# Output and feed-forward products as plain fp32 column tiles from unsplit weights, in a one-layer hybrid decoder step

**Profiler page.** The page is one execution under the profiler, slowest core; times in us unless marked ns, Lnnn a source line. Parts: engine busy times, 40 slices in busy tenths (PEclk is TensorE's granted clock), DMA queues, the critical chain, the costliest instruction groups (busy, mean ns, idle before and its releaser), DMA issues.

```text
span 838.6 us, 10134 instructions; the slowest of 8 cores (831.6 to 838.6 us)
## 1 busy us (share of the span) xinstructions
PE 801.9 (96%) x4334; PEld 577.9 (69%) x4334; DVE 515.7 (61%) x367; ACT 452.7 (54%) x383; POOL 49.1 (6%) x83
## 2 busy tenths in 40 slices
PE   4999999999999999999999999999999999999896
PEld 4999989888899778786656666666655555555463
DVE  4863352523343306246787888888787777777785
ACT  4832243324334207364668677767666666666575
POOL 0020000011000116201011000000000000000001
PEclk9999999999999999999999999999999999999998
DMA  9744255355533444799999999999999999999991
GB/s 272 265 160 151 91 180 219 141 181 172 179 93 127 152 142 164 244 300 244 313 332 317 343 349 341 330 340 346 345 335 338 342 344 340 328 343 344 344 321 58
DMA packets 34827, 215.32 MB, mean 257 GB/s; under 512 B 4989, under 2 KB 5038, under 8 KB 15694
## 3 DMA queue, kind: packets, MB, share of 16 engines
q1 hardware_dynamic: 31118, 199.83, 70.4%
q0 software_dynamic: 2368, 10.46, 4.5%
q10 hardware_dynamic: 1296, 4.39, 1.7%
HBM read 212.89 MB, written 1.78 MB: 256 GB/s over the span
## 4 chain that ended last, share of the span: by engine, by line
PE 64%; DMA 25%; ACT 3%; DVE 3%; POOL 2%; issue 1%; SPq 0%; DVEq 0%; ACTq 0%; POOLq 0%
PE psum L575 17%; PE psum L577 16%; PE psum L576 16%; DMA w_raw_high_place<-in_w_gate 9%; PE psum L634 8%; DMA w_raw_high_place<-in_w_up 6%; DMA w_raw_high_place<-in_w_down 6%; DVE w_lo L552 2%; DMA w_raw<-in_w 2%; ACT w_hi L547 2%; PE psum L596 2%; PE psum L823 1%; DVE w_lo_more L552 1%; PE psum L1081 1%; DMA w_raw<-in_w_kc 1%
## 5 line engine op out<-in xcount | busy, mean ns | idle before, releaser
L552 DVE TENSOR_TENSOR w_lo<-w_raw,w_hi 128x1536 fp32r<-128x1536 f32 (+4 forms) x76 | 137.9, 1820 | 151.0 <-ACT w_hi L547 150.7
L547 ACT ACTIVATE w_hi<-w_raw 128x1536 fp32r<-128x1536 f32 (+4 forms) x76 | 116.0, 1533 | 150.8 <-PE psum L577 69.4
L575 PE MATMUL psum<-w_hi,inputs_split 128*128 128x384 f32 (+4 forms) x432 | 149.6, 346 | 0.3 <-ACT general L1224 0.3
L576 PE MATMUL psum<-w_hi,inputs_split 128*128 128x384 f32 (+4 forms) x432 | 144.4, 334 | 0.0
L577 PE MATMUL psum<-w_lo,inputs_split 128*128 128x384 f32 (+4 forms) x432 | 144.3, 334 | 0.0
L575 PE MATMUL psum<-w_hi,mix_split 128*72 128x512 f32 x264 | 106.0, 402 | 4.2 <-DVE w_lo L552 2.6
L577 PE MATMUL psum<-w_lo,mix_split 128*72 128x512 f32 x264 | 104.3, 395 | 0.0
L576 PE MATMUL psum<-w_hi,mix_split 128*72 128x512 f32 x264 | 104.2, 395 | 0.0
L575 PEld LDWEIGHTS psum<-w_hi,inputs_split 128*128 128x128 f32 (+2 forms) x432 | 77.1, 179 | 21.2 <-issue 19.2
L576 PEld LDWEIGHTS psum<-w_hi,inputs_split 128*128 128x128 f32 (+2 forms) x432 | 77.3, 179 | 2.3 <-issue 0.2
L577 PEld LDWEIGHTS psum<-w_lo,inputs_split 128*128 128x128 f32 (+2 forms) x432 | 77.2, 179 | 2.2
(11 more groups left out here) (251 smaller groups left out, 1184.3 us busy)
## 6 DMA issues: line engine op xcount, KB each, us to landing
w_raw<-in_w SPq DMA_DIRECT2D x47, 768.0 KB, 6.0
w_raw<-in_w_gate SPq DMA_DIRECT2D x10, 1024.0 KB, 14.5
w_raw_low_place<-in_w_gate SPq DMA_DIRECT2D x9, 1024.0 KB, 20.5
w_raw_high_place<-in_w_up SPq DMA_DIRECT2D x9, 1024.0 KB, 21.4
w_raw_low_place<-in_w_up SPq DMA_DIRECT2D x9, 1024.0 KB, 23.3
w_raw_high_place<-in_w_down SPq DMA_DIRECT2D x9, 1024.0 KB, 25.8
w_raw_low_place<-in_w_down SPq DMA_DIRECT2D x9, 1024.0 KB, 26.0
w_raw_high_place<-in_w_gate SPq DMA_DIRECT2D x8, 1024.0 KB, 25.1
```

Of the source, the lines that this page charges most:

```text
L547: act.activation(w_hi[split_slot(i)][:, x], raw[raw_slot(i)][:, x], ACT.Copy).then_inc(whi_done, 1)
L552: dve.tensor_tensor(w_lo[split_slot(i)][:, x], raw[raw_slot(i)][:, x], w_hi[split_slot(i)][:, x].bitcast(F32), ALU.subtract).then_inc(wlo_ ...
L575: pe.matmul(out, a_hi_, b_hi_, start=first, stop=False, skip_group_check=True)
L576: pe.matmul(out, a_lo_, b_hi_, start=False, stop=False, skip_group_check=True)
```

**Starting point.**

| what | before |
|---|---|
| time, median | 838.84 us |
| profiled execution, own time | 840.45 us |
| its span (slowest core; all 831.6 to 838.6) | 838.6 us |
| PE busy | 801.9 us (96%) |
| PE weight loads | 577.9 us (69%) |
| VectorE busy | 515.7 us (61%) |
| ScalarE busy | 452.7 us (54%) |
| granted TensorE clock, all cores | 0.993 to 0.996 |
| read from HBM | 212.89 MB |
| GB/s in the slices from 440 to 800 us | 328 to 349 |

**Task.**

```
proj = rmsnorm(x) @ w_in            # 2048 -> queries, keys, values, pool inputs, GLA inputs
mix  = concat[attention | pooling mixer | gated linear attention]      # 2048 wide
x = x + mix @ w_o                                                      # 2048 x 2048
h2 = rmsnorm(x, norm2_g)
f = silu(h2 @ w_ffn_gate) * (h2 @ w_ffn_up)                            # 2048 -> 5632, twice
x = x + f @ w_ffn_down                                                 # 5632 -> 2048
y = rmsnorm(x, final_norm_g)
```

**Modification.** The chunks of `w_o`, `w_gate`, `w_up` and `w_down` are no longer split; TensorE reads the raw slot in plain fp32. The 64 prompt tokens fill half of the array's columns, so two 512-column blocks of the weights (or gate and up) are worked in the two column halves (`row_pair`, `gate_up_pairs`). The 8 decode tokens are worked apart, four blocks at a time in four column quarters (`row_quads`, `gate_up_quads`). x, h2's sums and y are laid out to match (two blocks of 512 columns on 64 + 64 partitions, decode in four groups of 32), and sums over both halves are made by small products with the constants `fold_two` and `fold_four`. The residual is added into the PSUM banks by a product with the identity. The places of the fp32r rings become raw slots: eighteen in turn. A slot is free when TensorE has used the chunk. Gate and up chunks alternate. At the start the sync engine issues seven of the nine loads of x, in between the first weights, and the table after them. The last chunk comes in two halves; each half of y is stored as it is scaled.

```diff
 def split_slot(i):
-    return (i + 2) % 3 if i < N_IN else (5, 4, 3)[(i - N_IN) % 3]
+    return (i + 2) % 3
...
+FIRST_SLOTS = (GATES, X0H, X0L, TAB, POOLM, X1H, X1L, X2H, X2L, 3, 4, 5, 6, 7, 8, 9, X3L, VALUES)
+SLOT_RING = (X0H, X0L, TAB, LATE, POOLM, X1H, X1L, X2H, X2L, 3, 4, 5, 6, 7, 8, 9, X3L, VALUES)
...
         def load(sp, i, halves=(0, 1)):
-            if b is not None:
+            b, slot = before(raw_slot, i), raw_slot(i)
+            if b is not None and b < N_IN:
                 sp.wait_ge(wlo_done, split_done(b))
...
+            elif b is not None:
+                sp.wait_ge(w_used, b + 1)
...
+        def row_pair(pe, i, b, src, first, last):
+            for s in range(2):
+                n = 2 * b + s
+                mm = pe.matmul(psum[OWN * s:OWN * s + OWN, b, :], src[:, 0:OWN], raw[raw_slot(i)][:, 512 * n:512 * n + 512],
+                               start=first, stop=last, skip_group_check=True)
+            return mm
+
+        def row_quads(pe, i, src, first, last):
+            for n in range(4):
+                mm = pe.matmul(psum[QUAD * n:QUAD * n + DEC, 2, :], src[:, OWN:MINE], raw[raw_slot(i)][:, 512 * n:512 * n + 512],
+                               start=first, stop=last, skip_group_check=True)
+            return mm
...
             sp.dma_start(gcol, gains).then_inc(gains_in, 16)
             load(sp, 0)
-            load(sp, 1)
-            load(sp, 2)
-            sp.wait_ge(x_in[6], 16)
+            for i in range(2, len(X_PIECES)):
+                a, b = X_PIECES[i]
+                sp.dma_start(x_st[:, a:b, :], xT_in[:, a:b, :]).then_inc(x_in[i], 16)
+                if i in (3, 5):
+                    load(sp, 1 if i == 3 else 2)
             sp.dma_start(tab, table).then_inc(consts_in, 16)
...
             def o_chunk(k):
-                pe.wait_ge(wlo_done, split_done(i))
-                s = split_slot(i)
-                for n in range(4):
-                    mm = three(pe, psum[0:MINE, n, :], mix_hi[:, k, :], mix_lo[:, k, :], w_hi[s][:, 512 * n:512 * n + 512],
-                               w_lo[s][:, 512 * n:512 * n + 512], k == 0, k == KT - 1)
+                pe.wait_ge(*arrived(i, 0))
+                src, first, last = mix[:, k, :], k == 0, k == KT - 1
+                if k % 2 == 0:
+                    row_pair(pe, i, 0, src, first, last)
+                    row_pair(pe, i, 1, src, first, last)
+                    row_quads(pe, i, src, first, last).then_inc(w_used, 1)
+                else:
...
+            def gate_up_pairs(j, q):
+                ig, iu = ffn_chunk("gate", j, q), ffn_chunk("up", j, q)
+                for k4 in range(4):
+                    k, cols = 4 * q + k4, slice(512 * k4, 512 * k4 + 512)
+                    for s, i in ((0, ig), (1, iu)):
+                        mm = pe.matmul(psum[OWN * s:OWN * s + OWN, 4 + 2 * (j % 2), :], h2[:, k, 0:OWN], raw[raw_slot(i)][:, cols],
+                                       start=k == 0, stop=k == KT - 1, skip_group_check=True)
+                return mm
...
+                    if last:
+                        row_pair(pe, i, 0, src, False, True).then_inc(down_bank, 1)
+                        pe.wait_ge(*arrived(i, 1))
+                        row_quads(pe, i, src, False, True).then_inc(down_bank, 1)
+                        row_pair(pe, i, 1, src, False, True).then_inc(w_used, 1)
...
         def _(act):
-            for i, (a, b) in enumerate(X_PIECES):
+            for i, (a, b) in enumerate(X_PIECES[0:2]):
                 act.dma_start(x_st[:, a:b, :], xT_in[:, a:b, :]).then_inc(x_in[i], 16)
```

More of the change, by code:

```diff
@@ L140, in core_table @@
         col("chunk_own")[r, r // CHUNK] = 1 / GATE_NORM
+    for r in range(P):
+        col("fold_two")[r, r % OWN::OWN] = 1
+        col("fold_four")[r, r % QUAD::QUAD] = 1
     for g in range(NPOOL):
@@ L195, in sem @@
             return ctx.enter_context(nc.semaphore(name))
-        raw_ring = sb("w_raw", [P, 3 * SLOT_IN])
-        hi_ring = sb("w_hi", [P, 3 * SLOT_IN], F32R)
-        lo_ring = sb("w_lo", [P, 3 * SLOT_IN], F32R)
+        with ExitStack() as early:
+            raw_ring = early.enter_context(nc.sbuf_tensor("w_raw", [P, 3 * SLOT_IN], F32))
+            w_hi, w_lo = [None] * 3, [None] * 3
+            for i in SPLIT_ORDER:
+                w_hi[i] = early.enter_context(nc.sbuf_tensor(f"w_hi{i}", [P, SLOT_IN], F32R))
+                w_lo[i] = early.enter_context(nc.sbuf_tensor(f"w_lo{i}", [P, SLOT_IN], F32R))
+        w_late = sb("w_whole", [P, 9 * SLOT_IN])
         tab = sb("tab", [P, TABLE_W])
@@ L311, in build @@
         wp = area(NPOOL, P, of=pool_mem)
-        x1 = area(D, base=0)
-        gf = area(D, base=4096)
-        h2 = area(KT, MINE)
+        x1 = area(2, 512, base=0)
+        x1_dec = area(512)
+        gf = area(2, 512, base=4096)
+        gf_dec = area(512)
+        h2 = area(KT, MINE, base=6144)
         sil = area(512)
         f_tok = area(512)
[L318 to L321, removed]
+        dec_gate = area(512)
+        dec_up = area(512)
+        dec_sil = area(512)
+        yt = area(2, 512)
+        y_dec = area(512)
+        squares = area(2, 512)
         consts_in = sem("consts_in")
@@ L339, in build @@
         rstd_done = sem("scales_done")
-        raw_in = [sem(f"raw_in{i}") for i in range(14)]
+        raw_in = [sem(f"raw_in{i}") for i in range(22)]
         first_in = [sem(f"first_in{n}") for n in range(2)]
@@ L506, in load @@
         def load(sp, i, halves=(0, 1)):
-            b = before(raw_slot, i)
-            if b is not None:
+            b, slot = before(raw_slot, i), raw_slot(i)
+            if b is not None and b < N_IN:
                 sp.wait_ge(wlo_done, split_done(b))
-                if b < N_IN and BLOCK_OF[b][0] in TILED:
+                if BLOCK_OF[b][0] in TILED:
                     sp.wait_ge(raw_used, raw_uses(b))
-            elif raw_slot(i) in (3, 4):
+            elif b is not None:
+                sp.wait_ge(w_used, b + 1)
+            elif slot in (3, 4, 5):
                 sp.wait_ge(raw_used, 4 * len(TILED))
[L518 to L521, removed]
+                sp.wait_ge(wlo_done, split_done(N_IN - 1))
+                if slot == 5:
+                    sp.wait_ge(w_used, N_IN - 2)
+            elif slot in (6, 7):
+                sp.wait_ge(w_used, N_IN - 1)
+            elif slot in (8, 9, X3L):
+                sp.wait_ge(w_used, N_IN)
+            elif slot in (X0H, X0L):
+                sp.wait_ge(w_used, AT["rc1", 0] + 1)
+            elif slot in (X1H, X1L):
+                sp.wait_ge(w_used, AT["rc1", 1] + 1)
+            elif slot in (X2H, X2L):
+                sp.wait_ge(w_used, AT["rc1", 2] + 1)
+            elif slot == LATE:
                 sp.wait_ge(st_out, 32)
                 sp.wait_ge(o_tr, 1)
-            elif raw_slot(i) == 10:
+            elif slot == TAB:
                 sp.wait_ge(pl_done, 2 * NPOOL)
-            elif raw_slot(i) == 11:
+            elif slot == VALUES:
                 sp.wait_ge(s_mm, 1)
-            elif raw_slot(i) == 13:
+            elif slot == GATES:
                 sp.wait_ge(z_mm, 5)
-            elif raw_slot(i) == 12:
+            elif slot == POOLM:
                 sp.wait_ge(pl_mm, 1)
@@ L555, in split_high @@
         def split_high(act, upto):
-            while act_at[0] <= min(upto, N_CHUNKS - 1):
+            while act_at[0] <= min(upto, N_IN - 1):
                 i = act_at[0]
                 act_at[0] += 1
-                b = before(split_slot, i) if i < N_IN or i >= N_IN + 3 else i - 3
+                b = before(split_slot, i)
                 if b is not None:
@@ L566, in split_low @@
         def split_low(dve, upto):
-            while dve_at[0] <= min(upto, N_CHUNKS - 1):
+            while dve_at[0] <= min(upto, N_IN - 1):
                 i = dve_at[0]
@@ new lines, in _ @@
+            pe.wait_ge(x1_done, 2)
+            block_turn(0, 6)
+            for m in range(4):
+                mm = pe.transpose(psum[:, 7, P * m:P * m + P], x1_dec[:, P * m:P * m + P], ident)
+            mm.then_inc(h2_tr, 1)
+            pe.wait_ge(x1_done, 3)
+            block_turn(1, 5)
+            block_kept(0)
+            block_kept(1)
+            pe.matmul(psum[:, 2, :], ident, x1_dec, start=True, stop=False, skip_group_check=True)
+            def gate_up_pairs(j, q):
[6 more added lines that the diff above has]
+                return mm
@@ new lines, in gate_up_quads @@
+            def gate_up_quads(j, q):
+                if j == 0 and q == 0:
+                    pe.wait_ge(n2, 3)
+                ig, iu = ffn_chunk("gate", j, q), ffn_chunk("up", j, q)
+                for h in range(2):
+                    for s, i in ((0, ig), (1, iu)):
+                        for e in range(2):
+                            k4, r0 = 2 * h + e, OWN * s + QUAD * e
+                            mm = pe.matmul(psum[r0:r0 + DEC, 5 + 2 * (j % 2), :], h2[:, 4 * q + k4, OWN:MINE],
```

(126 more changed lines are left out.)

338 lines of the change are left out of this document (120 added, 218 removed).

**After the run.** The edit hardly moved the run time (-0.28%).

The changed kernel takes 0.9972 of the time of before (95% interval 0.9960 to 0.9984): 2.4 us less, where 9.8 were forecast. The profiled execution took 837.7 us, its slowest core 835.9 (before 840.45 and 838.6).

A forecast was written before the change was run, and what follows sets the result against it. The prediction took the transfers to bound the kernel from 385 us on, leaving only the ends to gain: 838.8 - 7.5 (end) - 1 (closing) - 1.5 (start) = 829 us, with 818 to 842 us for 8 in 10.

The forecast's parts named there:

- likeliest class: Outcome class for the whole kernel's time: within 2% of before, given a chance of 0.69.
- The long middle stays at the speed of DMA: Last 148 weight chunks, from 385 us: a chunk arrives every 3.08 us, TensorE needs 2.6 to 2.9 us.
- Eighteen slots instead of eleven change little, since the queue is already full: Weight chunk slots in the long middle: more slots change little; no gain in the sum.
- PE should finish some 2.7 us after the last landing, 7.5 us gained: End of the products: without splits PE finishes near 823 us instead of after a last product starting at 830.20.
- The closing norm and stores 7 us instead of 8: After the last product: half the columns per operation, about 7 us instead of 8, 1 us gained.
- Earlier conversion at the start, 1 to 2 us: Start of the kernel: earlier conversion may give 1 to 2 us more, entered as 1.5.
- The way to the other side: Pairs and quads not overlapping, 1.08 us each: 3.25 us a chunk, TensorE the bound, 873 us; slower by over 2%: 0.08.

**Why the forecast was wrong: the gain lies ahead of the long middle, not at the end.**

The kernel takes 0.9972 of its former time (0.9960 to 0.9984), 2.4 us less; forecast were 829 us, 9.8 less. The time lies in the forecast range of 818 to 842 us and in its likeliest class, within 2%, but the gain is a quarter of what was argued, and it comes from another place: that the time fell so near is owed to a term that the forecast had put at nothing.

**The main cause.** From 440 us on the DMA engines are full, before and after the change: both kernels move 122.44 MB from 440 to 800 us, at 340 GB/s. What counts is how much they have moved by then, and how much work TensorE has left behind the last landings. With the new slots the transfers stand 1.56 MB further at 440 us, worth 4.6 us at that rate; the last chunk of `w_up` is taken up 3.4 us earlier, and the mean span fell by 3.0 us. Put back to eleven slots, with all the rest of the change, the kernel takes 1.0114 of the time of before (1.0097 without its longest execution), 10.5 to 11.9 us more than with eighteen, and has moved 3.77 MB less by 440 us. With the old order of the loads and eighteen slots nothing changes (0.9976), so the lead is owed to the slots. The change has two halves: plain products, which hold each slot until TensorE has used it and with eleven slots make the kernel about 1% slower, and seven more slots, which give back that and 0.3% more.

**"The long middle stays at the speed of DMA": right.** The products cost what was read from the few plain ones before: a chunk 2.7 us, estimated 2.6 to 2.9. With half of each chunk's bytes left out, from the 37th of the last 148 chunks on, the kernel took 13.4 us less than the changed one. TensorE waits 16.1 us in all for the transposed block of the gated values, which ScalarE copies right before the down products need it; with these waits taken away the kernel took only 4.5 us less. The forecast left out how near TensorE is, with these new waits: 13 us over the whole kernel. By the Trainium skill, TensorEngine Tiling (Array Packing), Key Properties, different tiles can load weights and multiply in parallel. This case's trace agrees: the two 64-column products of a pair start 0.01 us apart and take 0.89 us together over 512 fp32 columns, four of 8 columns 0.86.

**"Eighteen slots instead of eleven change little, since the queue is already full": wrong, and the first failed step.** The queue was full from 440 us on; before that it wasn't: from 300 to 440 us the kernel before moved 35.00 MB, where 340 GB/s would have moved 47.6. The term was put at nothing; it is the 1.56 MB above, 4.6 us at 340 GB/s. And eleven slots after the change aren't the eleven of before, where the split copies served as further buffers: without those copies eleven slots moved 2.21 MB less by 440 us.

**"PE should finish some 2.7 us after the last landing, 7.5 us gained": wrong, and the second failed step.** It took the last landing for what the last product waits on, and put that landing near 820 us in the kernel before, where the last chunk landed at about 823. But TensorE is already behind when the last eight chunks land. It ended 7.6 us behind the last landing, before and after (slowest cores), not 2.7. After its last wait for a transfer, for the last chunk of `w_up`, eight chunks of `w_down` are still to be worked. On the slowest core it is 30.7 us, before and after, from the take-up of that up chunk (its split before, its products after) to the last product, and in the mean of eight cores 30.2 before and 30.7 after: the end gained nothing and lost half a microsecond. The split and its hand-over, 5.3 us, went away. In their place came the second chunk of the gate and up pair, of which both must be there before either is worked, 2.7 us, and 2.6 us more around the two transposes (3.0 with their waits, against one of about 0.4). That TensorE's work sets this end was shown directly: with 6 us of decode products left out of seven of the last eight down chunks, the kernel took 6.1 us less (0.9899 of before).

**"The closing norm and stores 7 us instead of 8": 7.8 were measured** on the slowest core. **"Earlier conversion at the start, 1 to 2 us": no gain found.** TensorE is 0.9 us earlier at the end of its first key products (mean of eight cores) and 0.25 us earlier at its last input product; with the old issues put back, the mean span of the cores at full clock stood at 0.9962 of the kernel before, against 0.9959 with the new ones, a difference of 0.3 us.

**The way to the other side**, pairs and quads at 1.08 us each, didn't come: a pair took 0.885 us and a set of quads 0.86 in a row, and a change between pairs and quads costs 0.05 to 0.11 us.

**What to carry to other kernels.**

When work is taken off engines that feed a buffer, ask what those copies buffered: here eleven slots were enough only as long as the split copies held further chunks, and the change paid only because it brought seven more. Where transfers bind the middle of a kernel, count the bytes moved by its start, and read the end from the last wait for a transfer on, adding up the work behind it; don't add it to the last landing. A new wait that costs little in a stretch that transfers bind costs its full length where TensorE's work sets the end.

**What the runs showed of the hardware.**

- Two column halves or four quarters of TensorE in plain fp32 run side by side in unbroken rows: from quads to quads 0.86 us, from pairs to pairs 1.77 for two (0.885 each), from pairs to quads 1.82 for two, from quads to pairs 0.97 instead of 0.86. The Trainium skill, TensorEngine Tiling (Array Packing), Key Properties, says that a change of tiling mode drains the engine; here the whole price of one was 0.05 to 0.11 us.
- More slots don't make the transfers faster. With eighteen, a chunk of a feed-forward weight landed 33 to 34 us after its issue instead of 14.5 to 26 (medians by group), at the same 340 GB/s, and an issue of the sync engine took 2.1 to 6.7 us near the end, where before it mostly took 0.33. By the Trainium skill, DMA: Bandwidth & Descriptors, Specifications, memory limits a core to about 358 GB/s; the 340 measured with all cores busy are 5% under it.
- Eight cores with one program differ by 8 us in their spans (827.5 to 835.9 after), and the granted clock doesn't explain it (0.995 to 0.998). Core 1 was the slowest before and among the first after.
